# The mixer's mLSTM steps, the hyena filter's bias and the order of work in a two-layer trunk on eight cores

### What is the reference?

```python
def trunk_layer(x, mod, p, mixer):
    h = rmsnorm(x, p['g_ff1']) * (1 + part(1)) + part(0)
    x = x + 0.5 * part(2) * swiglu(h, p['w1_gate'], p['w1_up'], p['w1_down'])
    h = rmsnorm(x, p['g_mix']) * (1 + part(4)) + part(3)
    y, ctx_state = mixer(h)
    x = x + part(5) * y
    h = rmsnorm(x, p['g_ff2']) * (1 + part(7)) + part(6)
    x = x + 0.5 * part(8) * swiglu(h, p['w2_gate'], p['w2_up'], p['w2_down'])
...
# one chunk of the mLSTM
        num = jnp.einsum('bhts,bhse->bhte', s, vc) + w_inter[..., None] * jnp.einsum('bhtd,bhde->bhte', qc, C)
        den = jnp.sum(s, -1) + w_inter * jnp.einsum('bhtd,bhd->bht', qc, n)
        hc = num / jnp.maximum(jnp.abs(den), jnp.exp(-mt))[..., None]
...
        C_new = decay[..., None, None] * C + jnp.einsum('bhs,bhsd,bhse->bhde', wk, kc, vc)
...
    hs = (h_f + rev(h_b)).transpose(0, 2, 1, 3)
    hs = hs * lax.rsqrt(jnp.mean(hs * hs, -1, keepdims=True) + EPS)
    y = hs.reshape(b, L, GROUP_W) * p['g_mlstm'].astype(F32) * jax.nn.sigmoid(o.astype(F32))
...
# hyena_filter
    z = jnp.sin(fr * (z @ p['filt_w2'].astype(F32) + p['filt_b2'].astype(F32)))
    filt = z @ p['filt_w3'].astype(F32) + p['filt_b3'].astype(F32)
    return filt * jnp.exp(-dist[:, None] * deltas[None, :])
```

### Which lines change?

- The hyena filter's bias was a second f32 matmul into the same bank for each of eight token tiles; it is now added by VectorE, from a copy in all 128 rows of `pack1`, into a buffer of its own, before the product with the window. The sums of squares of half 0 stand between the filter's tiles 3 and 4.
- In the first feed-forward block, twelve j (six groups) are done on half 0 before half 1 is begun, in place of six. Two modulation groups move from there to layer 0's mixer. TensorE waits for one k of `hT` at a time.
- The mLSTM's decay of the state is a GpSimd product ahead of the addition, which is left to VectorE as two operations on both heads. The sum of the two directions and its square go to GpSimd, and so does the product with the gate; VectorE's parts of `n` (second half) and `my` become one or two wide operations.
- The copy of the state to bf16 on ScalarE moves from `u` to the step behind `n` (`cb`); the norm's `rsqrt` becomes a step of its own (`mr`).
- The second half of the global preparation is dealt out between the gate projections; `mm`, `scl` and the scaling of q move into the side list. Each third attention unit takes two pieces, and all pieces of the local preparation fit in ahead of unit 77.

```diff
-        if (l, s) == (0, 0) and g >= 3:
-            return ((0, 1 + g),)
+        if (l, s) == (0, 0) and g >= 5:
+            return ((0, g - 1),)
...
-        return [(0, i) for i in range(12, 18)] if l == 0 else []
+        return [(0, i) for i in range(10, 18)] if l == 0 else []
...
-    def pe_h(self, l, s, c):
-        self.PE.wait_ge(*self.upto("act_h", (l * 3 + s) * 16 + c * 8 + 7))
+    def pe_h(self, l, s, c, k):
+        self.PE.wait_ge(*self.upto("act_h", (l * 3 + s) * 16 + c * 8 + k))
...
-    UNITS = tuple((j, c) for c in range(2) for j in range(6)) + tuple((j, c) for j in range(6, NFF) for c in range(2))
+    def ff_units(self, l, s):
+        n = 12 if (l, s) == (0, 0) else 6
+        return [(j, c) for c in range(2) for j in range(n)] + [(j, c) for j in range(n, NFF) for c in range(2)]
...
+            if (l, s, n) == (0, 0, 8):
                 self.pe_tail((0, 0))
             w = self.weights(("gu", l, s, g))
             pg = self.bank(("act_sg", (l, s, j, c)))
             pu = self.bank(("dve_a", (l, s, j, c)))
-            if n == 0 or c == 1:
-                self.pe_h(l, s, c)
             for k in range(8):
+                self.pe_h(l, s, c, k)
...
-        first = 4 if tag == (0, 0) else 0
+        ACT, tag, units = self.ACT, (l, s), self.ff_units(l, s)
+        first = 9 if tag == (0, 0) else 0
...
-        out += [("gt", 1, 0), ("q", 0, 1), ("gl", 0, 0), ("q", 1, 1), ("k", 0, 1), ("k", 1, 1), ("kv", 4, 0), ("cum", 0, 0)]
-        out += [("kv", t, 0) for t in (5, 6, 7)] + [("gx", 0, 0)] + [("og", t, 0) for t in (4, 5)] + [("mm", 0, 0), ("og", 6, 0), ("og", 7, 0)]
-        out += prep(0, 1)
-        out += [("qs", x, c) for c in (0, 1) for x in ((0, 1) if c == 0 else (2, 3))] + [("scl", 0, 0)]
-
-        ml = [("qs", x, c) for c in (0, 1) for x in ((2, 3) if c == 0 else (0, 1))]
-        ml = [("w", 0, 0), ("w", 1, 0), ml[0], ml[1], ml[2], ml[3]]
+        gates = [("gt", 1, 0), ("q", 0, 1), ("gl", 0, 0), ("q", 1, 1), ("k", 0, 1), ("k", 1, 1), ("kv", 4, 0), ("cum", 0, 0), ("kv", 5, 0), ("kv", 6, 0), ("kv", 7, 0)]
+        gates += [("gx", 0, 0)] + [("og", t, 0) for t in (4, 5, 6, 7)]
+        second = prep(0, 1)
+        for i, x in enumerate(gates):
+            out.append(x)
+            if i and i % 3 and second:
+                out.append(second.pop(0))
+        out += second
+
+        qs = [[("qs", x, c)] for c in (0, 1) for x in ((0, 1) if c == 0 else (2, 3))]
+        late_qs = [[("qs", x, c)] for c in (1, 0) for x in ((0, 1) if c else (2, 3))]
         jobs = self.mix_mods(l)
+        fill = [[("w", 0, 0)], [("w", 1, 0)]] + qs
         for i in range(8):
-            ml += [("u", 0, i), ("u", 1, i), ("n", 0, i), ("n", 1, i)]
+            fill += [[("u", 0, i)], [("u", 1, i)]]
+            if i >= 5:
+                fill.append([("mr", i - 1, 0)])
+            fill += [[("n", 0, i), ("cb", 0, i)], [("n", 1, i), ("cb", 1, i)]]
+            if i == 0:
+                fill += [[("mm", 0, 0)]]
+            if i in (1, 2):
+                fill += late_qs[i * 2 - 2:i * 2]
+            if i >= 5:
+                fill.append([("my", i - 1, 0)])
             if i < 7:
-                ml += [("w", 0, i + 1), ("w", 1, i + 1)]
+                fill += [[("w", 0, i + 1)], [("w", 1, i + 1)]]
+            if i == 0:
+                fill += [[("scl", 0, 0)]]
             if i < len(jobs):
-                ml.append(("mod", jobs[i], 0))
+                fill.append([("mod", jobs[i], 0)])
             if i >= 4:
-                ml.append(("ms", i, 0))
-                ml.append(("my", i, 0))
+                fill.append([("ms", i, 0)])
             if i >= 5:
-                ml.append(("mt", i - 1, 0))
-        ml.append(("mt", 7, 0))
-        late = prep(1, 0) + prep(1, 1)
+                fill.append([("mt", i - 1, 0)])
+        fill += [[("mr", 7, 0)], [("my", 7, 0)], [("mt", 7, 0)]]
+        fill += [[x] for x in prep(1, 0) + prep(1, 1)]
...
-            if ml:
-                out.append(ml.pop(0))
-            elif late:
-                out.append(late.pop(0))
+            if fill:
+                for xs in fill[0:2 if n % 3 == 2 else 1]:
+                    out += xs
+                fill = fill[2 if n % 3 == 2 else 1:]
...
-            elif kind == "u":
+            elif kind == "cb":
                 if i < 7:
                     ACT.wait_ge(*self.upto("dve_C", (l, x, i + 1)))
                     if i:
                         ACT.wait_ge(*self.upto("pe_n", (l, x, i - 1)))
                     self.act_Cb(l, x, i + 1)
-            elif kind == "ms":
+            elif kind == "mr":
...
-                self.after(DVE, ("pe_u2", (l, x, i)), ("dve_C", (l, x, i)), ("act_Cb", (l, x, i)), ("dve_dec", l))
-                if i and not i % 2:
-                    DVE.wait_ge(*self.upto("dve_snap", (l, x, self.ORDER[x][i - 1] // 2)))
-                for j in range(2):
-                    for g in range(2):
-                        rows = slice(g * 64, g * 64 + 64)
-                        y = DVE.stt(Clo[rows, x, j, :], Clo[rows, x, j, :], m["dec"][rows, t, x * 2 + j:x * 2 + j + 1],
-                                    pb[rows, j * 130 + g * 65:j * 130 + g * 65 + 65], ALU.mult, ALU.add)
+                self.after(DVE, ("pe_u2", (l, x, i)), ("pool_dec", (l, x, i)))
+                for g in range(2):
+                    rows = slice(g * 64, g * 64 + 64)
+                    y = DVE.tt(Clo[rows, x, :, :], Clo[rows, x, :, :], pb[rows, 0:260].rearrange("p (a b) -> p a b", a=2)[:, :, g * 65:g * 65 + 65], ALU.add)
                 y.then_inc(*self.done("dve_C", (l, x, i + 1)))
...
-                    DVE.wait_ge(*self.upto("dve_hn", (l, 1 - x, 7 - i)))
-                    for hh in range(4):
-                        y = DVE.stt(hv[:, hh, :], nv[:, hh, 0:64], rd[:, hh:hh + 1], hv[:, hh, :], ALU.mult, ALU.add)
-                    y.then_inc(*self.done("dve_hn", (l, x, i)))
+                    if i > 4:
+                        DVE.wait_ge(*self.upto("dve_ss", (l, i - 1)))
+                    else:
+                        DVE.wait_ge(*self.upto("dve_P", l))
+                    DVE.tt(R4(m["sq1"][:, x, :]), nv[:, :, 0:64], rb, ALU.mult).then_inc(*self.done("dve_hn", (l, x, i)))
...
-                self.after(DVE, ("act_ss", (l, x)), ("dve_hn", (l, 0, x)), ("dve_hn", (l, 1, x)), ("pool_go", (l, 7)))
+                DVE.wait_ge(*self.upto("act_ss", (l, x)))
                 for q, t in enumerate((x, 7 - x)):
-                    for hh in range(4):
-                        hc = slice(hh * 64, hh * 64 + 64)
-                        y = DVE.stt(m["sgo"][:, t, hc], m["hf"][:, t, hc], m["ssn"][:, q, hh:hh + 1], m["sgo"][:, t, hc], ALU.mult, ALU.mult)
-                y.then_inc(*self.done("dve_ya", (l, x)))
+                    hv = R4(m["hf"][:, t, :])
+                    y = DVE.tt(hv, hv, m["ssn"][:, q, :].unsqueeze(2).to_broadcast([128, 4, 64]), ALU.mult)
+                y.then_inc(*self.done("dve_hm", (l, x)))
...
+                self.after(POOL, ("dve_C", (l, x, i)), ("act_Cb", (l, x, i)), ("dve_dec", l))
+                if i and not i % 2:
+                    POOL.wait_ge(*self.upto("dve_snap", (l, x, self.ORDER[x][i - 1] // 2)))
+                t = self.ORDER[x][i]
+                POOL.tt(self.Clo[:, x, :, :], self.Clo[:, x, :, :], m["dec"][:, t, x * 2:x * 2 + 2].unsqueeze(2).to_broadcast([128, 2, 65]), ALU.mult
+                        ).then_inc(*self.done("pool_dec", (l, x, i)))
...
+                self.after(POOL, ("dve_hn", (l, x, i)), ("dve_hn", (l, 1 - x, 7 - i)))
+                POOL.tt(hv, hv, m["sq1"][:, x, :], ALU.add).then_inc(*self.done("pool_add", (l, i, x)))
+                POOL.wait_ge(*self.upto("pool_add", (l, i, x)))
+                POOL.tt(m["sq1"][:, x, :], hv, hv, ALU.mult).then_inc(*self.done("pool_sq", (l, i, x)))
+            elif kind == "my":
+                POOL.wait_ge(*self.upto("dve_hm", (l, x)))
+                for t in (x, 7 - x):
+                    POOL.wait_ge(*self.upto("pool_go", (l, t)))
+                    y = POOL.tt(m["sgo"][:, t, :], m["hf"][:, t, :], m["sgo"][:, t, :], ALU.mult)
+                y.then_inc(*self.done("pool_ya", (l, x)))
...
+            if t == 4:
+                for k in range(8):
+                    self.pe_sq((0, 0), k, 0)
+            pb = B["f3", t] = self.bank(("dve_f3a", t))
             PE.wait_ge(*self.upto("act_sin", (1, t // 4)))
-            PE.mm(pb[:], f["z2"][:, TK(t)], f["fw3"][:, :], True, False)
-            PE.mm(pb[:], self.ones_f[0:1, :], f["fb3"][0:1, :], False, True).then_inc(*self.done("pe_f3", t))
+            PE.mm(pb[:], f["z2"][:, TK(t)], f["fw3"][:, :], True, True).then_inc(*self.done("pe_f3", t))
...
+            tmp = f["fb"][:, t % 2, :]
             DVE.wait_ge(*self.upto("pe_f3", t))
-            DVE.tt(self.filt[:, :, t, :], B["f3", t][:].rearrange("p (a b) -> p a b", a=2), f["wnd"][:, t, :].unsqueeze(1).to_broadcast([128, 2, 256]), ALU.mult
```

(81 more changed lines are left out.)

32 lines of the change are left out of this document (13 added, 19 removed), and 4 rows, old and new, of the table CHAIN.

### Where does the old version spend its time?

The page is one execution under the profiler, slowest core; times in us unless marked ns, Lnnn a source line. Parts: engine busy times, 40 slices in busy tenths (PEclk is TensorE's granted clock), DMA queues, the critical chain, the costliest instruction groups (busy, mean ns, idle before and its releaser), DMA issues.

```text
span 1705.2 us, 26619 instructions; the slowest of 8 cores (1702.6 to 1705.2 us)
## 1 busy us (share of the span) xinstructions
PE 1538.4 (90%) x9496; PEld 763.5 (45%) x9496; DVE 618.6 (36%) x1338; ACT 588.6 (35%) x1077; POOL 181.8 (11%) x281
## 2 busy tenths in 40 slices
PE   5899999997767899999999999999667789999996
PEld 1334444454544444444444444446444444444443
DVE  2222211447765544121123221135675454411113
ACT  2241111656653425111133111165665442511114
POOL 1000000222131000000000000031212101000000
PEclk9999999997889999999999999999797999999998
DMA  9988824706525478984098764430301547852022
GB/s 186 188 142 122 125 42 63 128 1 133 101 40 102 75 124 146 172 145 86 17 165 140 122 120 78 70 79 1 91 8 28 100 75 126 146 98 38 0 52 99
DMA packets 31500, 160.87 MB, mean 94 GB/s; under 512 B 3947, under 2 KB 7659, under 8 KB 17548
## 3 DMA queue, kind: packets, MB, share of 16 engines
q0 software_dynamic: 23664, 141.71, 49.5%
q1 hardware_dynamic: 7708, 17.46, 3.2%
HBM read 289.29 MB, written 9.45 MB: 175 GB/s over the span
## 4 chain that ended last, share of the span: by engine, by line
PE 80%; DVE 8%; issue 5%; ACT 5%; DMA 1%; DVEq 0%; POOL 0%; ACTq 0%; SPq 0%; POOLq 0%
PE ps L71 79%; DVE sb_arena L90 2%; DVE sb_Clo L90 2%; ACT sb_arena L77 2%; DVE sb_arena L80 2%; ACT sb_hT L77 1%; DMA sb_arena<-pack 1%; ACT sb_rstd L77 1%; DVE sb_arena L93 1%; ACT sb_sqb L77 1%; PE ps L74 0%; ACT L77 0%; DVE sb_f32s L80 0%; DVE sb_arena L96 0%; DVEq L68 0%
## 5 line engine op out<-in xcount | busy, mean ns | idle before, releaser
L71 PE MATMUL ps<-sb_hT,sb_slot 128*128 128x512 bf16 x2432 | 546.1, 383 | 14.9 <-ACT sb_hT L77 14.1
L77 ACT ACTIVATE sb_arena<-ps 128x512 bf16<-128x512 f32 (+6 forms) x556 | 287.2, 546 | 585.6 <-PE ps L71 583.4
L71 PE MATMUL ps<-sb_arena 128*128 128x512 bf16 (+5 forms) x2424 | 402.2, 312 | 60.5 <-ACT sb_arena L77 36.4
L71 PEld LDWEIGHTS ps<-sb_hT,sb_slot 128*128 128x128 bf16 x2432 | 235.9, 99 | 299.4 <-issue 33.1
L71 PEld LDWEIGHTS ps<-sb_arena 128*128 128x128 bf16 (+1 forms) x2424 | 199.5, 104 | 255.3 <-issue 105.0
L80 DVE TENSOR_TENSOR sb_arena<-sb_arena,ps 128x512 bf16<-128x512 f32 (+1 forms) x208 | 125.9, 605 | 476.8 <-PE ps L71 471.4
L71 PE MATMUL ps<-sb_hT,sb_arena 128*128 128x512 bf16 x1088 | 237.1, 379 | 0.0
L77 ACT ACTIVATE sb_sqb<-sb_xT 128x512 bf16<-128x512 f32 x112 | 68.9, 626 | 327.0 <-DVE sb_xT L90 303.2
L90 DVE SCALAR_TENSOR_TENSOR sb_xT<-ps,sb_Gcoef,sb_xT 128x512 f32<-128x512 f32 x96 | 72.1, 751 | 277.6 <-PE ps L71 277.6
L71 PEld LDWEIGHTS ps<-sb_hT,sb_arena 128*128 128x128 bf16 x1088 | 105.6, 98 | 126.1 <-issue 0.3
L71 PE MATMUL ps<-sb_arena,sb_slot 128*128 128x512 bf16 x608 | 138.6, 379 | 3.8 <-DVE sb_arena L80 3.8
(11 more groups left out here) (109 smaller groups left out, 915.3 us busy)
## 6 DMA issues: line engine op xcount, KB each, us to landing
sb_slot<-w_gu POOLq DMA_DIRECT2D x27, 1024.0 KB, 16.8
sb_slot<-w_ada POOLq DMA_DIRECT2D x25, 1024.0 KB, 11.2
sb_arena<-w_gu POOLq DMA_DIRECT2D x17, 1024.0 KB, 19.2
sb_arena<-w_down POOLq DMA_DIRECT2D x24, 704.0 KB, 7.6
sb_arena<-w_ada POOLq DMA_DIRECT2D x11, 1024.0 KB, 13.3
sb_slot<-w_in POOLq DMA_DIRECT2D x10, 1024.0 KB, 16.2
sb_slot<-dftF POOLq DMA_DIRECT2D x6, 1024.0 KB, 17.7
sb_slot<-dftG POOLq DMA_DIRECT2D x8, 768.0 KB, 7.9
```

The lines of the kernel that those rows point to most:

```text
L71: return BLANK if self.e is None else self.e.matmul(out, lhsT=lhsT, rhs=rhs, start=start, stop=stop)
L77: return BLANK if self.e is None else self.e.activation(out=out, in_=in_, func=func, bias=bias, scale=scale)
```

### How long did it take before?

| what | before |
|---|---|
| time, median of 3 (lowest to highest) | 1714.16 us (1714.06 to 1714.98) |
| the profiled execution: its time, its span | 1706.25 us, 1705.2 us |
| TensorE busy in the span; VectorE, ScalarE, GpSimd | 90%; 36%, 35%, 11% |
| TensorE busy in 90 to 110 us (feed-forward 1 of layer 0, near its start) | 15.82 of 20 us |
| TensorE busy in 400 to 420 us, and granted clock | 17.05 of 20 us, 0.68 |
| TensorE busy in 440 to 460 us, and granted clock | 14.58 of 20 us, 0.91 |
| TensorE busy in 460 to 480 us, and granted clock | 13.19 of 20 us, 0.83 |
| TensorE busy in 480 to 500 us, and granted clock | 10.16 of 20 us, 0.78 |
| VectorE, ScalarE, GpSimd busy in 480 to 500 us | 14.74, 9.26, 2.50 us |
| busy share of the 16 DMA engines in 0 to 58.65 us; 73 to 90 us; 420 to 440 us; 440 to 460 us | 0.97; 1.03; 0.62; 0.61 |

### What happened to the run time?

Faster: a run takes 3.0% less time than it did.

| what | before | after |
|---|---|---|
| time, median (lowest to highest) | 1714.16 us (1714.06 to 1714.98) | 1662.89 us (1662.20 to 1663.57) |
| ratio | | 0.970, 95% interval 0.9681 to 0.9719 |
| the profiled execution: its time, span of the slowest core | 1706.25 us, 1705.2 us | 1662.20 us, 1661.1 us |
| TensorE, VectorE, ScalarE, GpSimd busy in the span | 90%, 36%, 35%, 11% | 91%, 36%, 35%, 13% |

What follows compares the result with a forecast made beforehand. TensorE, busy 90% of the span, was taken to bound the kernel, with some 167 us idle and a lowered clock to win from. 1714 - 18 (front) - 44 (both mixers) = 1652 us, between 1628 and 1684 us.

Steps and rivals of the forecast that it cites:

- The front, forecast at 18 us: Start of the kernel: bias removal, less waiting for hT and less idle time in 90 to 110 us, together about 18 us.
- each of eight bias matmuls takes about 2 us, removing them takes 16 us off the path: Front: nothing else fills TensorE's time in the eight bias matmuls, so removing them gains 16 us.
- The 3 us by which the larger pack1 would delay the start: Front: pack1 grows by 0.26 MB with DMA engines 0.97 busy, so the start at 15.2 us slips by perhaps 3 us.
- The mixers, forecast at 44 us: Both mixers: VectorE holds TensorE; less VectorE work, fewer waits and a higher clock, less new waits, give 44 us.
- The state updates: Mixer, per layer: four 0.28 us state updates of a step become two, 18.0 us becoming about 9.
- some 20 us of VectorE work leave a stretch: Mixer, per layer: halved state updates and wider operations take some 20 us of VectorE work out of a 100 us stretch.
- The transposes that wait for VectorE's gating (28.7 us in both layers) should lose 20: Mixers: TensorE's transposes waiting for VectorE's gating, 28.7 us in both layers, should lose 20 us of that wait.
- the wait for the final scale: Mixers: TensorE's wait of about 7 us a layer for the final scale should lose nearly all 14 us.
- the 10 us forecast: Mixers: TensorE's 36.4 us behind ScalarE lose about 10, as the state's copy no longer stands ahead of an exponential.
- the new waits: Mixers: new waits on GpSimd and on modulation weights arriving in faster rounds give back about 8 us.
- Its term of 8 us: Mixers: with fewer gaps the granted clock, 0.68 to 0.91 there, rises, gaining some 8 us in both layers.
- The rival: Mixers: GpSimd joins the state's chain; 32 pieces each waiting 2.5 us more lose 80 us, about 1732 us; slower: chance 0.04.

### Why was the prediction right in direction and range, and what was off in size?

The measured outcome: 1714.16 us became 1662.89 us, 51.3 us less, where 62 us less were forecast (1652 us). Two things made it. One is the removal of the filter's bias matmuls from TensorE at the start: alone, on the kernel before, it gave 18 to 19 us (ratio 0.9889). The main cause of the rest is the relief of VectorE in the mLSTM's steps, above all by the decay that went to GpSimd: with that decay alone put back on VectorE the changed kernel took 0.9825 of before in place of 0.970, some 21 us more, and with all of the mLSTM's operations put back 0.9873, some 30 us more. The other parts, the new order of the mixer's steps, the pace of the pieces and the twelve j in front, each undone alone, left the time where it was (0.9705, 0.9681 and 0.9689, against 0.970 with an interval of 0.9681 to 0.9719). From before over the bias alone and the two kernels with operations put back to the changed one, the 0.0300 are 0.0111 for the bias, 0.0016 (inside the intervals) for the order and the front's other parts, 0.0048 for VectorE's other operations and 0.0125 for the decay; they add up by construction, being the steps from one kernel to the next.

**The front, forecast at 18 us.** The first feed-forward matmul came 24.5 us earlier on the slowest core, and of that 4.9 us went again in the feed-forward block that follows. The step "each of eight bias matmuls takes about 2 us, removing them takes 16 us off the path" held for the bias itself, but the term was too small. The product matmuls that stayed, 1 us each before, took 0.85 us each for the first three tiles and then 0.43 us; with the bias alone removed the eight tiles ended 21 us earlier. The step from 0.85 to 0.43 us is that from TensorE's lower to its upper clock level: on the slowest core of the changed kernel the clock's records begin with a granted 1.00 at 31.0 us, in the middle of unbroken f32 matmuls, and there the spacing falls. On the same core before, the first such record is at 77.6 us, in the first feed-forward unit, and all matmuls of the eight tiles, half of them with a single row, stand 1 us apart; why 1 us and not 0.85 us wasn't tested. (Ahead of the first record a window prints 1.00 for want of another value; the spacing of the rows tells the level.) (The Trainium skill, "TensorE: Matmul & The Clock Gate", Part 1, says that TensorE's clock starts throttled and that activity releases it; the changed kernel's trace agrees, while before, 30 us of unbroken matmuls, half of them with a single row, did not release it.) The 3 us by which the larger pack1 would delay the start did not come: the first matmul is at 15.20 us, as before (15.25 us). TensorE's wait for hT, 7.49 us before and 9.01 us with the bias alone removed, is 3.95 us on the slowest core of the changed kernel and 2.6 us on five others, where TensorE waits for one k of hT at a time; no run undoes that part alone.

**What the front gave back.** On the slowest core TensorE waited 5.04 us for the third weight group, and after the gap it ran at the lower level for some 4 us:

```profile
56.00:69.00 13.00, 10.11 (x47) 4.41 (x45) 2.66 (x4) 1.79 (x3) 4.23 (x8) 0.98 0.85 178
70.00:75.00 5.00, 3.80 (x10) 1.35 (x11) 0.00 (x0) 0.13 (x1) 0.00 (x0) 0.50 1.02 175
...
85.00:90.00 5.00, 4.77 (x18) 1.61 (x15) 0.00 (x0) 1.68 (x4) 0.00 (x0) 0.81 1.03 170
```

These are windows of core 0 after: start and end, length, busy time of TensorE, its weight loads, VectorE, ScalarE and GpSimd (with the number of instructions), granted clock, DMA share, GB/s. The clock is 0.98, then 0.50 after the wait, and 0.81 in 85 to 90 us. Cores 2, 5 and 6 of that run had no such wait. With six j on half 0 in place of twelve no core had it, yet the kernel took the same time within the measurement's width (0.9689).

**The mixers, forecast at 44 us.** On the slowest core they gave 13.4 and 13.7 us, 27 us. The mechanism, VectorE sets the pace of the mLSTM's stretch, was right. Within each of the two orders of steps the length of this stretch follows VectorE's busy time in it (core 0, layer 0; layer 1, us; the first two kernels have the old order, the others the new one, which puts more steps into the stretch):

| kernel | stretch | VectorE busy |
|---|---|---|
| before | 77.5; 74.2 | 55.3; 53.9 |
| changed, with the old order of steps | 61.7; 60.0 | 42.7; 41.6 |
| changed, all of the mLSTM's operations put back | 81.0; 76.1 | 62.4; 60.5 |
| changed, the decay alone put back | 75.7; 74.9 | 58.0; 56.5 |
| changed | 67.8; 63.5 | 50.2; 48.5 |

In the old order 12.6 and 12.3 us less of VectorE's work shortened it by 15.8 and 14.2 us, in the new order 12.2 and 12.0 us by 13.2 and 12.6 us. For the decay alone it is 7.9 us for 7.8 us of work in layer 0, but 11.4 us for 8.0 us in layer 1: there the update's place in the chain from one state to the next may count as well as VectorE's load, and no run separates the two. The state updates took 18.0 us in layer 0 and take 9.2 us, as forecast. Two steps of the sum failed.

First, "some 20 us of VectorE work leave a stretch": 12.2 us do, against the kernel with all operations put back. Counted by operations over layer 0, 13.4 us left: 8.8 us of state updates, 3.5 us of the sum of the two directions (6.9 us as 32 operations, 3.4 us as 8) and 1.1 us of the product with the norm and the gate. These are the latter two before, core 0:

```profile
L90 DVE SCALAR_TENSOR_TENSOR sb_arena<-ps,sb_arena 128x64 f32<-128x64 f32 x32 | 6.9, 277 | 0.8
L90 DVE SCALAR_TENSOR_TENSOR sb_arena<-sb_arena 128x64 bf16<-128x64 f32 x32 | 6.6, 278 | 2.3 <-ACT sb_arena L77 2.3
```

So some 4 of the 20 us were never in the operations that were changed. Another 2.5 us were lost because the product with the norm takes 0.722 us, not 0.42 us: its 32 operations with 6.6 us became 8 with 5.5 us, where 3.0 us are taken with the old order of steps. The reason for these 2.5 us is GpSimd. Timeline of the changed kernel, core 0:

```profile
454.99 4.36 POOL L80 TENSOR_TENSOR sb_arena<-sb_arena 128x256 f32<-128x256 f32 x6 [6.55 <-DVE sb_arena L87]
...
455.90 1.71 DVE L80 TENSOR_TENSOR sb_arena<-sb_arena 128x256 f32<-128x256 f32 x2
...
460.59 0.75 DVE L80 TENSOR_TENSOR sb_arena<-sb_arena 128x256 f32<-128x256 f32 x2
```

The same pair takes 1.71 us while GpSimd works and 0.75 us when it doesn't; in the run with the old order of steps, where none of its eight runs beside a GpSimd product or sum, the operation takes 0.421 us on the mean. (The Trainium skill, "SBUF — State Buffer", section "Who interferes with whom", says that a VectorE instruction with two SBUF inputs contends with a GpSimd instruction that reads SBUF; the trace agrees.)

Second, I added up TensorE's waits as if each were time to be had. "The transposes that wait for VectorE's gating (28.7 us in both layers) should lose 20" took a group of waits by its line. Only the two longest of its six, 6.08 and 7.23 us, stand before the mLSTM's transposes; the other four, 15.4 us, stand in the stretch of the hyena and local attention behind its long L90 operations. These are the two long ones and the first of the four, before the change, core 7:

```profile
498.26 0.59 PE L74 MATMUL ps<-sb_packb,sb_arena 128*128 128x128 bf16 x4 [6.08 <-DVE sb_arena L90]
...
535.25 0.66 PE L74 MATMUL ps<-sb_packb,sb_arena 128*128 128x128 bf16 x8 [4.58 <-DVE sb_arena L90]
...
1302.69 0.58 PE L74 MATMUL ps<-sb_packb,sb_arena 128*128 128x128 bf16 x4 [7.23 <-DVE sb_arena L90]
```

The four are there after the change to the tenth of a microsecond:

```profile
502.10 1.01 PE L74 MATMUL ps<-sb_packb,sb_arena 128*128 128x128 bf16 x8 [4.58 <-DVE sb_arena L90]
537.40 0.61 PE L74 MATMUL ps<-sb_packb,sb_arena 128*128 128x128 bf16 x8 [2.03 <-DVE sb_arena L90]
```

The 13.3 us of the mLSTM's own did not shrink either: 16.3 us behind GpSimd took their place, as the gate's product now ends there. Of "nearly all 14 us" of the wait for the final scale 9 us went (6.85 and 7.07 us became 2.36 us in each layer), and 17.7 us behind ScalarE, more than the 10 us forecast. But with the old order of steps, where nearly all of it was back (7.1 and 6.8 us, and 33.1 us behind ScalarE), the kernel took the same time. Where VectorE paces this stretch, a wait that is taken away from TensorE comes back as another as long as VectorE's work is the same. Of the new waits, forecast to give back about 8 us, those on GpSimd are these 16.3 us in the place of 13.3 us, and that on modulation weights is 0.7 us.

**The clock.** It rose in the mLSTM's stretch as forecast, from 0.87 to 0.97 on core 0 in layer 0 and from 0.87 to 0.95 in layer 1. Its term of 8 us can't be told apart from the others, but it isn't what made the gain: on core 1 the clock in this stretch of layer 0 went only from 0.91 to 0.92, and the stretch still became 10.1 us shorter (76.7 to 66.6 us).

**The rival**, that GpSimd becomes a link of the chain and makes it slower: it became one, at 0.40 us a decay and with 16.3 us of waits in front of the transposes, but the decay stands ahead of the step that needs it, and of the 18.2 us that TensorE waits for the state's update when VectorE does it all, 3.1 us are left.

### What carries over to other kernels?

Before waits are added up to a gain, find the engine that sets the pace of the stretch, and count the work that leaves that engine: here 12 us less of VectorE's work shortened a stretch by 13 us, while a new order of the steps, which cut two waits of 7 us to 2.4 us, moved time from one stage to the next and won nothing. A total by line and releaser can join waits of different stages; look up each of its longest members in the timeline first. Small matmuls can cost more than their own time: here 16 us of bias matmuls took another 5 us with them, as those around them ran slower. And a second engine that takes work over may slow the first one's operations on the same memory while both run: VectorE's products with the norm, both inputs in SBUF, took 0.72 us on the mean instead of 0.42 us, those of the same size with one input in PSUM kept their 0.42 us. So place its work where the first reads PSUM or is idle.

### What did the runs show of the hardware that I had not expected?

- A stretch at a granted clock of 0.81 appeared in some executions, alike on two or four neighbouring cores and for 5 to 15 us at a time: 43 us in all on cores 0 and 1 of the profiled execution after, 32 us on cores 2 and 3, 15 us on cores 4 to 7, none before. 43 us at 0.81 are some 8 us of matmul time, an estimate (0.19 of 43 us). The cores' spans follow it only in part: 1661.1 us on core 0 with 43 us of it, but 1650.6 us on core 2 with 32 us and 1658.2 us on core 4 with 15 us. The runs with six j and with one piece had none on any core, and were the fastest, 0.9689 and 0.9681; their small lead over the changed kernel may be no more than that. All four profiled variants that ran on one chip (the bias alone, six j, all operations put back, one piece) had none, and both that ran on another chip (the old order of steps, the decay put back) had it on cores 0 to 3, so the chip may decide it rather than the kernel. Why it comes and goes wasn't tested. (The Trainium skill, "TensorE: Matmul & The Clock Gate", Part 1, tells of a peak-current limit at 13/16 of the clock, 0.81, once three cores of a die run dense matmuls, which holds while the load lasts; the level agrees, but here it was let go after 5 to 15 us with the dense matmuls going on.)
- A VectorE addition of 64x130 f32 with one input in PSUM takes 0.287 us and a multiply-and-add of 64x65 takes 0.281 us: twice the columns in the same time, so here two wide additions cost half of four small multiply-and-adds. As the operation is another one too, this isn't the price of the columns alone.
